# Search rounds spread over other units, and both transposed heads copied by ScalarE

**Profiler page.** The page is one execution under the profiler, slowest core; times in us unless marked ns, Lnnn a source line. Parts: engine busy times, 40 slices in busy tenths (PEclk is TensorE's granted clock), DMA queues, the critical chain, the costliest instruction groups (busy, mean ns, idle before and its releaser), DMA issues.

```text
span 401.9 us, 8006 instructions
## 1 busy us (share of the span) xinstructions
PE 377.2 (94%) x3082; PEld 301.4 (75%) x3082; DVE 247.7 (62%) x550; ACT 185.9 (46%) x362; POOL 204.7 (51%) x177
## 2 busy tenths in 40 slices
PE   7899999999995999899899999899999688999996
PEld 7589776688873777677577777688888476899875
DVE  1824333799997388889887758878762025235432
ACT  5844535716505226233662575377577124335410
POOL 2558243096484354455657676759669343202410
PEclk9999999999997899989899999999999699999999
DMA  7653311115033032111111113213113610000022
GB/s 256 202 183 103 108 53 54 52 52 159 14 99 98 0 88 71 53 54 52 52 54 52 54 56 90 67 52 107 52 55 100 215 61 5 2 2 2 26 80 104
DMA packets 17205, 30.53 MB, mean 76 GB/s; under 512 B 3416, under 2 KB 3856, under 8 KB 17168
## 3 DMA queue, kind: packets, MB, share of 16 engines
q1 hardware_dynamic: 17168, 30.02, 23.8%
HBM read 27.92 MB, written 2.10 MB: 75 GB/s over the span
## 4 chain that ended last, share of the span: by engine, by line
PE 67%; DVE 20%; issue 6%; ACT 2%; POOL 2%; DMA 2%; SPq 0%; DVEq 0%; ACTq 0%; POOLq 0%
PE bank L641 40%; PE bank L660 6%; DVE arena L1247 4%; DVE small L1246 4%; DVE arena L1329 4%; PE bank L604 3%; PE bank L750 3%; PE bank L731 2%; PE bank L767 2%; PE bank L793 2%; DVE arena L1267 2%; DMA arena<-in_x 2%; POOL rstd L1480 2%; PE bank L867 2%; PE bank L812 1%
## 5 line engine op out<-in xcount | busy, mean ns | idle before, releaser
L1474 POOL TENSOR_TENSOR w_lo<-w_raw,w_hi 128x512 fp32r<-128x512 f32 (+1 forms) x89 | 121.4, 1385 | 71.0 <-ACT w_hi L925 70.8
L930 ACT ACTIVATE arena<-bank 128x512 f32<-128x512 f32 (+5 forms) x83 | 42.4, 530 | 102.5 <-PE bank L604 52.3
L641 PE MATMUL bank<-in_hi,w_hi 128*128 128x512 f32 (+2 forms) x168 | 67.6, 402 | 0.9 <-ACT arena L930 0.6
L641 PE MATMUL bank<-w_hi,in_hi 128*128 128x512 f32 x160 | 66.2, 414 | 0.3 <-ACT arena L930 0.3
L1562 POOL TENSOR_SCALAR arena<-arena,small 128x128 f32<-128x128 f32 (+3 forms) x32 | 35.8, 1129 | 60.4 <-DVE small L1312 60.4
L641 PE MATMUL bank<-in_lo,w_hi 128*128 128x512 f32 (+2 forms) x168 | 65.5, 390 | 0.1
L641 PE MATMUL bank<-in_hi,w_lo 128*128 128x512 f32 (+2 forms) x168 | 65.4, 389 | 0.0
L641 PE MATMUL bank<-w_hi,in_lo 128*128 128x512 f32 x160 | 63.2, 395 | 0.0
L641 PE MATMUL bank<-w_lo,in_hi 128*128 128x512 f32 x160 | 63.1, 395 | 0.0
L925 ACT ACTIVATE w_hi<-w_raw 128x1024 fp32r<-128x1024 f32 (+1 forms) x45 | 47.0, 1048 | 26.9 <-PE bank L641 23.0
L1329 DVE SCALAR_TENSOR_TENSOR arena<-arena,cols 128x512 f32<-128x512 f32 x36 | 40.5, 1125 | 1.3
(11 more groups left out here) (180 smaller groups left out, 555.4 us busy)
## 6 DMA issues: line engine op xcount, KB each, us to landing
w_raw<-in_w_in SPq DMA_DIRECT2D x36, 512.0 KB, 3.6
arena<-in_x SPq DMA_DIRECT2D x8, 512.0 KB, 5.2
w_raw<-in_w_out SPq DMA_DIRECT2D x8, 512.0 KB, 3.6
out<-arena SPq DMA_DIRECT2D x8, 256.0 KB, 2.0
w_raw<-in_w_in SPq DMA_DIRECT2D x1, 288.0 KB, 6.6
consts<-constants SPq DMA_DIRECT2D x1, 144.0 KB, 4.5
gate<-constants SPq DMA_DIRECT2D x1, 80.0 KB, 5.9
dnw<-in_dn_norm_w SPq DMA_DIRECT2D x1, 64.0 KB, 5.4
```

The lines of the kernel that those rows point to most:

```text
L641: ins = nc.tensor.matmul(dst, a, b, start=(k == k_tiles(name)[0] and m == 0), stop=(k == k_tiles(name)[-1] and m == 2))
L930: nc.scalar.activation(dst, at_bank(key)[:, :] if src is None else src, func, **kw).then_inc(free(key), 1)
L1474: nc.gpsimd.tensor_tensor(w_lo[:, u % SPLIT_RING, c], w_raw[:, u % RAW_RING, c], w_hi[:, u % SPLIT_RING, c].bitcast(F32), ALU.subtract).th ...
```

**Old kernel.**

| what | value |
|---|---|
| median of 3 runs | 404.16 us (401.35 to 404.63) |
| the profiled execution: time, span | 403.62 us, 401.9 us |
| busy: TensorE, VectorE, GpSimd, ScalarE | 377.2, 247.7, 204.7, 185.9 us |
| chain that ended last: TensorE, VectorE | 67%, 20% |
| TensorE's mean granted clock | 0.975 |
| TensorE's waits, 60 to 300 us: for VectorE's probT copies | 5.6 us in 4 waits |
| the same: for ScalarE's copies (at the logits' matmuls) | 2.9 us in 2 waits |

**Task.**

```python
hn = rms_norm(h, ln_w[layer])
proj = hn @ w_in[layer]
(aq, ak, av, ag, iq, ik, iw, dq, dk, dv, dz, db, da) = jnp.split(proj, split_points, axis=-1)
q_a, k_a = rms_norm(aq, attn_q_norm_w), rms_norm(ak, attn_k_norm_w)   # per head
...
score = jnp.einsum("bqhs,bqh->bqs", jax.nn.relu(s), wb)   # s: indexer queries x keys
_, idx = lax.top_k(score, topk)                             # topk = 128
logits = einsum(q, k_sel) * (D ** -0.5)
o = einsum(softmax(logits), v_sel)
o_a = o * jax.nn.silu(ag)
...
qkv = silu(causal_depthwise_conv(concat([dq, dk, dv]), dn_conv_w))
o_d = chunk_gated_delta_rule(l2_norm(cq), l2_norm(ck), cv, beta, g)
h = h + concat([o_a, rms_norm(o_d) * silu(dz)]) @ w_out[layer]
```

**Patch.** The rounds of the search are taken from one list and dealt to the units by a table: 6 beside the last two units of the keys' projection (ak; none before), 15 beside aq (16 before), 14 beside av (16), 10 beside dk (12), 2 beside dq (4) and 1 beside dv (none). They now stand after the unit's other steps, where in aq and av they stood right behind the unit. The copies to probT were shared, even heads by ScalarE and odd ones by VectorE; now VectorE copies both in query block 0 and ScalarE both in blocks 1 to 3. The steps ("dK", 0) and ("dec", 0) stand between the last pair's transposes and its product, no longer ahead of the last unit of ag. GpSimd's second halves of w_lo are put behind the pair in the last two av units too.

```diff
     plan.extend([("kiT",), ("gcum",)])
+    search = [("topk", qb, i, 16) for qb in range(1, NT) for i in range(16)]
+    rounds = {"ak": (0, 0, 4, 2), "aq": (4, 3, 4, 4), "av": (5, 4, 3, 2), "dk": (3, 3, 3, 1), "dq": (1, 0, 1, 0),
+              "dv": (1, 0, 0, 0), "ag": (0, 0, 0, 0)}
+
+    def seek(name, n):
+        for _ in range(rounds[name][n]):
+            plan.append(search.pop(0))
+
...
                 plan.append(("causal", s[1]))
+        seek("ak", n)
     plan.append(("norm", "ak"))
     for n in range(4):
         unit("aq", n)
-        plan.append(("topk", 1, n, 4))
         if n == 0:
             plan.append(("root", "ak"))
         if n == 1:
             plan.append(("scale", "ak"))
+        seek("aq", n)
...
         if p < PAIRS:
             plan.append(("qk", p))
+        else:
+            plan.extend([("dK", 0), ("dec", 0)])
         if p:
             plan.append(("av", p - 1))
...
         unit("av", n)
-        plan.append(("topk", 2, n, 4))
...
         if n >= 2:
             pair(n - 2)
+            plan.append(("second_lo", plan_unit()))
+        seek("av", n)
...
         unit("dk", n)
         pair(n + 2)
         plan.append(("second_lo", plan_unit()))
-        plan.extend([("topk", 3, 3 * n + i, 16) for i in range(3)])
+        seek("dk", n)
...
             if (g, n) == ("ag", 3):
-                plan.extend([("fourbanks",), ("dK", 0), ("dec", 0)])
+                plan.append(("fourbanks",))
...
-            if g == "dq":
-                plan.append(("topk", 3, 12 + n, 16))
+            seek(g, n)
...
                 elif kind == "pt":                       # ScalarE
-                    if i % 2 == 0:
-                        if i >= 2:
-                            wait_av(act, i // 2 - 1)
+                    if i >= AH:
+                        wait_av(act, i // 2 - 1)
                         copy_out(s, probT[:, i % 2, 0:n], src=at_bank(s)[:, 0:n])
...
                 elif kind == "pt":                       # VectorE
-                    if i % 2:
+                    if i < AH:
                         if i >= 2:
                             wait_av(dve, i // 2 - 1)
```

More of the change, by code:

```diff
@@ L137, in make_plan, with plan_unit @@
             plan.append(("scale", "ak"))
+        seek("aq", n)
     plan.extend([("kT", j) for j in range(4)])
     plan.append(("norm", "aq"))
+    def plan_unit():
+        return max(s[1] for s in plan if s[0] == "main") + AHEAD
     def pair(p):
@@ L162, in make_plan @@
             pair(n - 2)
-    def plan_unit():
-        return max(s[1] for s in plan if s[0] == "main") + AHEAD
+            plan.append(("second_lo", plan_unit()))
+        seek("av", n)
     for n in range(4):
@@ L1020, in _ @@
                         n = (i // AH + 1) * P
+                        if i == 0:
+                            act.wait_ge(q_scale_ready, 2)
                         act.wait_ge(nmx_ready, i + 1)
@@ L1023, in _ @@
                             wait_full(act, ("pt", i - 2))
-                        if i == 0:
-                            act.wait_ge(q_scale_ready, 2)
                         nc.scalar.activation(prob[:, i % 2, 0:n], masked[:, i % 2, 0:n], ACT.Exp, bias=nmx[:, i:i + 1],
```

**Forecast.** TensorE was taken to set the pace, stopping where VectorE is late with probT. From 404.2 us, minus 6 (late stops, clock, last pair) plus 3 (early stage) gave about 401; predicted 401.0 us, range 396.5 to 405.5.

**Outcome.** Change in run time: -0.5%.

| | kernel before | changed kernel |
|---|---|---|
| median (lowest to highest), 20 runs each, in turn | 402.97 us (401.04 to 404.64) | 400.99 us (399.43 to 403.48) |
| ratio after / before, 95% interval | | 0.995 [0.9932, 0.9969] |
| the profiled execution: time, span | 403.62, 401.9 us | 400.23, 398.5 us |
| TensorE's mean granted clock in it | 0.975 | 0.987 |

A forecast was written before the change was run, and what follows sets the result against it.

The forecast's parts named there:

- The early loss of 3 us: Before the first product: rounds around the keys' norm delay power and queries' norm, TensorE waits; about 3 us net cost.
- The late stops: TensorE's idle time from 160 to 197 us, waiting for VectorE's probT: 3.4 of 3.9 us expected to go.
- The early stop of 4.5 us: TensorE idle 4.49 us in 120 to 128 us because VectorE is late with probT; no gain expected there.
- The clock loss of 1.8 us: TensorE's granted clock of 0.91 over 20 us, with the stop in 160 to 180 us: 1.8 us expected to go.
- The last pair, 0.8 us by judgement: Keys' work put before the last pair's product: expected to save 0.8 us, part of the 6 us gain.
- The way to slower: Early-stage gaps lower TensorE's clock and ScalarE's serial copies delay twelve pairs by 0.3 us: 408.5 us; slower given 0.10.

**Why the prediction was right on the time and wrong in part of its reasons.**

Unit names are those of the diff, numbered from 0: dq 3 is the fourth unit of the projection dq.

The main cause of the measured 0.5% (402.97 to 400.99 us) is one pair of parts: ScalarE makes both copies of the transposed heads from the second query block on, and the search's rounds thin out in the last units before the convolution that the last dq evacuation waits for (three from dk 3 to dq 2 instead of six, the others earlier). A pair of this kind alone, put into the kernel before, took 399.96 us beside 402.29 us (0.994 [0.9921, 0.9959]). The copies alone took 403.42 us beside 402.56 us (1.0022 [1.0004, 1.004]); all the rest of the change without the copies took 404.0 us (1.0036 [1.0009, 1.0064]). A loss in the early stage takes 2.4 to 3.3 us off the gain: with no round ahead of the keys' norm, and VectorE's idle time behind it filled with rounds, the changed kernel ran in 397.71 us (0.989 against 0.995).

Point by point:

- **The time.** Forecast was 401.0 us, from 404.2 - 6 + 3 = 401.2, and 400.99 us was measured. Part of that closeness is luck: the kernel before ran at 402.97 us over 20 runs, not at the 404.16 us of three runs that the sum started from, so the gain was 2.0 us and not 3.2.
- **The early loss of 3 us: borne out.** The prediction said that the two rounds ahead of the keys' norm would move the power's end to about 90 us, leave VectorE idle some 4 us before the scaling, push the queries' norm by about 6 us and make TensorE wait up to three times for 1.5 to 2 us. The trace after has the power end at 89.6 us, 4.33 us of idle time, ScalarE's squares of that norm 5.9 us later, three waits for w_lo of 4.8 us in all (the longest 2.0), and the first dk unit 3.0 us late. Rounds moved from ahead of the norm and from behind the scaling into the idle time between them removed 4.5 of the 4.8 us; which of the two moves did how much no run shows.
- **The late stops: the step that failed.** The prediction put all 3.9 us that TensorE idled between 160 and 197 us down to the attention product's waits for VectorE's probT copies, and expected 3.4 us of it to go. In the trace before only 1.73 and 0.54 us, 2.27 in all, are such waits. The other 1.62 us is a wait of the logits' matmuls for ScalarE's evacuation of the last dq unit, and ScalarE waited there 2.08 us for VectorE's fourth dk convolution. The copies could not take it away: 2.3 us went, and 1.58 us stayed in the changed kernel. With the copies alone the step failed further. VectorE had no pause of more than 0.5 us from 160 us on, that wait grew to 3.4 us, and of the 4.2 us won at the last dq unit 1.0 us reached the first dv unit. Rounds had to leave as well: three of the six from dk 3 to dq 2, put beside the first dk units, brought the stop back to 1.6 us. The prediction had counted only ScalarE's room, not VectorE's sum of work up to the next point where TensorE needs it. The Trainium skill, page "Perfetto Trace Analysis", section "Optimizing Scalar/DVE Operations", says that offloading some work to ScalarE may make sense if VectorE is saturated. VectorE was busy 15.71 of 17 us from 180 to 197 us, and the offloading alone gave 1.0022, with rounds moved as well 0.994.
- **The early stop of 4.5 us: misread as well.** The prediction gave it, too, to VectorE's probT copies. In the trace before the stops from 122 to 128.4 us are 1.6 us for GpSimd, 1.3 us for ScalarE's evacuation and 2.0 us for VectorE's copy. In the changed kernel one stop of 3.2 us for VectorE's copy is left there.
- **The clock loss of 1.8 us: it went, and more with it in this one execution.** The trace after shows 1.00 from 160 to 225 us, where the one before has 0.91 from 160 to 180 and 0.94 from 197 to 225, some 3.5 us in all (20 x 0.09 + 28 x 0.06). The first of the two is borne out in every trace: with the 1.73 us stop gone, or broken into 0.55 and 0.82 us, the changed kernel and all five variants have 1.00 from 160 to 180 us. The second is not the same in every execution. The early dip stayed: 0.61 over 128 to 136 us costs 3.1 us, as against 8 x 0.14 + 8 x 0.29 = 3.4 us over 120 to 136 before.
- **The books of the two traces.** From 136 to 300 us TensorE's idle time fell from 5.5 to 2.4 us, from 60 to 136 us it rose from 5.0 to 8.1 us: the two cancel. What is left of the 3.4 us between the spans is the 3.5 us of late clock loss. This holds for these two executions; over the runs the gain is 2.0 us. The mean granted clock of the changed kernel's 20 runs is 0.983, that of 25 runs of the kernel before 0.979; by an estimate (0.004 of 403 us) that is 1.6 of the 2.0 us.
- **The last pair, 0.8 us by judgement: not resolved.** With the first keys' transposes put back where they were the kernel took 401.29 us (0.9964 [0.9934, 0.9993]). TensorE reached the last ag unit 1.4 us sooner with them moved, and two later waits, 0.8 and 0.4 us, took most of that back.
- **The way to slower** (gaps that lower the clock, and serial copies of ScalarE holding up twelve pairs by 0.3 us): it did not come. Twelve times 0.3 is 3.6 us, and the rest of the way from 401 to its 408.5 us was not worked out. The one wait of the product for ScalarE's copies in a kernel where ScalarE makes both is 0.9 us, at the last pair. Behind the three new gaps of 1.1, 2.0 and 1.7 us the clock stayed 1.00 up to 128 us.

**What to carry to other kernels.**

When a profile shows one engine waiting for another, ask what the waiting engine meets next if that wait goes: here it met the same late engine a unit further on. Read each stop of a stretch for its own releaser before giving the stretch to one cause: 1.62 of 3.9 us belonged to another wait. Moving the wait alone did not pay (1.0022), moving it and thinning the late engine's work did (0.994); thinning alone was not run. Work moved into idle time is free only if nothing in program order behind it heads a long chain; two rounds of 1 us ahead of a norm, with the idle time behind it left open, cost some 3 us through a power, a scaling and the next weight split. Count the idle time that a move opens on the engine, and not only the work that it spreads.

**What the hardware showed that was not expected.**

The same stop does not always lower the granted clock. The changed kernel and the one with the keys' steps put back run the same plan up to 225 us and both stop for 1.6 us before the first dv unit (dv 0). These are the windows of the latter:

```profile
180.00:197.00 17.00, 15.38 (x82) 11.24 (x80) 13.53 (x28) 8.80 (x20) 11.19 (x8) 1.00 0.19 62
197.00:225.00 28.00, 28.00 (x148) 21.03 (x143) 20.86 (x44) 15.06 (x28) 16.35 (x12) 0.94 0.19 57
```

The changed kernel has 1.00 in both. In these lines the clock is the third number from the end. The dip costs 28 x 0.06 = 1.7 us, and from dv 0 to dv 1 it is 10.0 us here and 8.4 us there. So the spans of two single executions can differ by as much as this change gains, and 20 runs of the changed kernel spread from 399.43 to 403.48 us.

The convolution's first step on VectorE takes from 0.47 to 1.5 us for the same 128x512. These are two instances of it in the changed kernel, and GpSimd's instructions around them:

```profile
174.55 1.42 DVE L1339 TENSOR_SCALAR arena<-arena,cols 128x512 f32<-128x512 f32 x1
...
181.29 0.47 DVE L1339 TENSOR_SCALAR arena<-arena,cols 128x512 f32<-128x512 f32 x1
...
174.41 2.71 POOL L1486 TENSOR_TENSOR w_lo<-w_raw,w_hi 128x512 fp32r<-128x512 f32 x2
180.86 2.48 POOL L1574 TENSOR_SCALAR arena<-arena,small 128x256 f32<-128x256 f32 x2 [3.73 <-DVE small L1324]
```

The long one started 0.14 us behind the start of a w_lo subtraction of GpSimd, the short one 0.43 us behind the start of another GpSimd operation. It is so in all seven traces: each of the 21 instances that began 0.13 to 0.24 us behind the start of a subtraction took 1.37 to 1.52 us, and those that began beside the other operation 0.47 to 0.81 us. The Trainium skill, page "SBUF — State Buffer", section "SBUF: two separate sides", says that some operations of VectorE and GpSimd take a shared pair of ports as an exclusive lock. The long instances fit that and the short ones only in part, since GpSimd was busy there too; no run here tests it.
